# w_up copied to DRAM in bf16 early in the kernel, and loaded from that copy in the up phases

**Trace summary.** One profiled execution on the slowest core, in us unless ns is written; L12 is line 12 of the kernel. 1 busy time (PEld: TensorE's weight loads), 2 busy tenths in 40 slices (PEclk: granted clock), 3 DMA queues, 4 the chain that ended last, 5 costly groups with the idle time before them and its releaser, 6 DMA issues.

```text
span 1278.5 us, 22707 instructions; the slowest of 8 cores (1262.5 to 1278.5 us)
## 1 busy us (share of the span) xinstructions
PE 1074.6 (84%) x7006; PEld 543.6 (43%) x7006; DVE 580.8 (45%) x1433; ACT 370.6 (29%) x567; POOL 540.7 (42%) x648
## 2 busy tenths in 40 slices
PE   2697899999469989987434699989998999989995
PEld 0354555433235545554312344444444444445342
DVE  0242444434557778887438304740385027710122
ACT  0122222222025656665412232123212322123000
POOL 5274655121004433445215573337542773246332
PEclk9798999999579999998567799999999999989998
DMA  9889975874246768765998695129622872048001
GB/s 148 129 135 165 153 126 104 196 153 130 61 108 158 161 167 194 177 194 124 191 229 201 121 153 118 55 92 156 115 99 83 136 145 84 34 83 133 1 33 50
DMA packets 98756, 162.83 MB, mean 127 GB/s; under 512 B 12524, under 2 KB 54760, under 8 KB 97616
## 3 DMA queue, kind: packets, MB, share of 16 engines
q0 software_dynamic: 31952, 74.24, 36.3%
q1 hardware_dynamic: 64376, 78.73, 21.8%
q10 hardware_dynamic: 2312, 8.41, 1.6%
HBM read 195.68 MB, written 39.87 MB: 184 GB/s over the span
## 4 chain that ended last, share of the span: by engine, by line
PE 68%; DMA 10%; DVE 7%; issue 5%; POOL 5%; ACT 3%; POOLq 1%; SPq 1%; DVEq 0%; ACTq 0%
PE pp L1667 17%; PE pp L1642 17%; PE pp L574 12%; PE pp L550 6%; PE pp L1615 4%; DMA arenaX<-w_in 2%; PE pp L1277 2%; DMA ATT<-arenaY 2%; DMA arenaZ<-OL 2%; DMA arenaY<-c_cs 1%; PE pp L1656 1%; POOL arenaX L842 1%; DMA arenaX<-xt 1%; ACT arenaX L1354 1%; POOLq L447 1%
## 5 line engine op out<-in xcount | busy, mean ns | idle before, releaser
L574 PE MATMUL pp<-arenaX,arenaY 128*128 128x512 bf16 (+2 forms) x1080 | 248.0, 376 | 14.8 <-DMA arenaX<-w_in 9.9
L1642 PE MATMUL pp<-arenaY 128*128 128x512 bf16 x1024 | 234.7, 388 | 10.0 <-ACT arenaY L1722 9.2
L1667 PE MATMUL pp<-arenaX,arenaY 128*128 128x512 bf16 x1024 | 223.1, 379 | 0.0
L1911 POOL TENSOR_TENSOR arenaY<-arenaY 128x512 bf16<-128x512 f32 x128 | 132.4, 1034 | 118.1 <-ACT arenaY L1739 117.2
L1642 PEld LDWEIGHTS pp<-arenaY 128*128 128x128 bf16 x1024 | 99.1, 99 | 129.3 <-issue 21.1
L574 PEld LDWEIGHTS pp<-arenaX,arenaY 128*128 128x128 bf16 x1080 | 99.0, 100 | 129.0 <-issue 36.7
L1667 PEld LDWEIGHTS pp<-arenaX,arenaY 128*128 128x128 bf16 x1024 | 99.7, 98 | 118.4 <-issue 0.4
L1354 ACT ACTIVATE arenaX<-pp,negm 128x1024 bf16<-128x1024 f32 x96 | 107.3, 1118 | 122.4 <-PE pp L1277 109.6
L828 POOL TENSOR_TENSOR arenaY<-arenaY 128x256 bf16<-128x256 f32 (+4 forms) x76 | 47.2, 621 | 204.6 <-DVE arenaY L744 204.4
L1739 ACT ACTIVATE arenaY<-pp 128x512 f32<-128x512 f32 x128 | 76.5, 598 | 164.0 <-PE pp L1642 121.4
L550 PE MATMUL pp<-arenaY,arenaX 128*128 128x512 bf16 x384 | 89.2, 391 | 28.1 <-DMA arenaY<-xt 24.3
(11 more groups left out here) (199 smaller groups left out, 1457.0 us busy)
## 6 DMA issues: line engine op xcount, KB each, us to landing
arenaY<-w_up POOLq DMA_DIRECT2D x64, 512.0 KB, 6.5
arenaY<-xt POOLq DMA_DIRECT2D x49, 256.0 KB, 7.3
arenaX<-VV SPq DMA_DIRECT2D x69, 130.0 KB, 3.9
arenaX<-w_down POOLq DMA_DIRECT2D x8, 1024.0 KB, 9.6
arenaX<-w_in POOLq DMA_DIRECT2D x28, 256.0 KB, 15.9
arenaX<-xt POOLq DMA_DIRECT2D x26, 256.0 KB, 7.7
arenaZ<-xo SPq DMA_DIRECT2D x10, 512.0 KB, 5.1
y_p<-arenaZ ACTq DMA_DIRECT2D x10, 512.0 KB, 2.7
```

The lines of the kernel that those rows point to most:

```text
L574: ins = e.matmul(out[:, c0:512], lhsT=x_t[:, c, :], rhs=wj[j][:, c, c0:512], start=c == 0, stop=c == 7)
L1642: ins = e.matmul(ps[use % 4], lhsT=wup[rk % 4][:, k % 2, c, :], rhs=x1T[:, c, :], start=c == 0, stop=c == 7)
L1667: ins = e.matmul(ps[use % 4], lhsT=hT[:, c, t * 128:(t + 1) * 128], rhs=wdn[:, c, half * 512:(half + 1) * 512], start=c == 0, stop=c == 31)
L1911: e.tensor_tensor(out=hT[:, k, :], in0=relu_t[hk % 2], in1=relu_t[hk % 2], op=ALU.mult).then_inc(s_hT, 1)
```

**Old kernel.**

| what | value |
|---|---|
| time, median of 3 runs | 1283.43 us (1280.51 to 1290.99) |
| span of the profiled execution, slowest core | 1278.5 us |
| spans of the 8 cores | 1262.5 to 1278.5 us |
| PE busy | 1074.6 us (84%) |
| POOL busy | 540.7 us (42%) |
| DMA issued by GpSimd (q0, with casts) | 74.24 MB written, 36.3% of 16 engines |
| HBM read / written | 195.68 / 39.87 MB |
| chain that ended last | PE 68%, DMA 10%, DVE 7%, issue 5%, POOL 5%, ACT 3% |

**Reference program.**

```python
mix = einsum('bte,ed->btd', heads, w_out)
x1 = layernorm(ALPHA * x + mix, ln1_g, ln1_b)
h = square(relu(einsum('btd,df->btf', x1, w_up)))
ffn = einsum('btf,fd->btd', h, w_down)
return layernorm(ALPHA * x1 + ffn, ln2_g, ln2_b)
```

**Patch.** The 16 blocks of w_up are copied once, DRAM to DRAM with the cast, into a scratch tensor `WUB`: twelve behind the load of the sample rows' x, near the end of the first stage, and four in the attention stage, at heads 4, 12, 20 and 28 of 96. GpSimd waits for all 16 ahead of the first ring load. The 64 ring loads then read `WUB` (512 KB each) where they read `w_up` (1 MB each).

```diff
+    WUB = dscr("WUB", [16, 128, 2048], BF16).ap()
+    s_wub = sem("w_up_bf16_written")
...
             elif what == "load_x":
                 for k in x:
                     load_x(k)
+                if x == [32]:
+                    for k in range(12):
+                        up_to_bf16(e, k)
...
+    def up_to_bf16(e, k):
+        e.dma_start(out=WUB[k], in_=w_up[k]).then_inc(s_wub, 16)
...
                 pool_combine(e, ("qr", P_OWN + i))
+            if H in (4, 12, 20, 28):
+                up_to_bf16(e, 12 + H // 8)
...
-            e.dma_start(out=wup[k % 4].rearrange("p k c f -> p (k c f)"), in_=w_up[k % 16]).then_inc(s_wup[k % 4], 16)
+            e.dma_start(out=wup[k % 4].rearrange("p k c f -> p (k c f)"), in_=WUB[k % 16]).then_inc(s_wup[k % 4], 16)
...
         gate(0)
         gate(1)
+        e.wait_ge(s_wub, 256)
         for k in range(4):
             ring(k)
```

**After the run.** The edit cost 4.0% of the run time.

The changed kernel takes 1339.38 us (median; 1287.21 us for the kernel before beside it), a ratio of 1.0398 with a 95% interval of 1.036 to 1.0437: about 51 us slower.

The account below looks back on a forecast made before the run. The prediction took TensorE to bound the output stage from 717 us. It summed 8 + 3 + 1 - 5.5 = 6.5 us, less a little for slack, taking 1283.4 to 1288 us, 8 times in 10 between 1274 and 1303.

Parts of the forecast that it names:

- The output stage is bound by TensorE; bf16 loads give it nothing there: Output stage, from 717 us: TensorE busy 126.12 of 130 us, no product waits for w_up, so bf16 loads gain TensorE nothing.
- Sixty-four loads free about 90 us of engine time, nearly all off the path: Ring loads of w_up: each 0.52 MB block falls from about 3.3 to 1.9 us, freeing about 90 us.
- The entry to the output stage saves 5.5 us: Entry to output stage: four w_up blocks ahead of the OL tile, each 1.4 us cheaper, save about 5.5 us.
- The copies cost 3.3 us each: The w_up copies: 3.3 us each from the cast queue's time per MB; twelve make 40 us of all DMA engines.
- Sharing the engines should make the last stores about that much longer, once on the path: 8 us: End of first stage: the burst lengthens the last v stores by about one 7.77 us wait, costing 8 us.
- until about 340 us, past the end of the stage: First stage's end: the burst issued at 283 us plus existing DMA work keeps the engines occupied until about 340 us.
- The end of the stage and the decode rows behind the burst add about 3 us: Behind the burst: the stage's end, holding for the last stores, and the decode rows together add about 3 us.
- The four in the attention: 1 us: Attention stage: four copies spread over 90 us cost 1 us in all.
- The strongest way to the other side: Rival: stores interleave with the burst nearly undisturbed, only the output stage's entry changes, giving 1277 us; no separate chance given.

**Why the prediction was wrong.**

**The main cause of the loss.** Twelve copies issued at once near the end of the first stage hold all 16 DMA engines for about 60 us, 4.9 us a block, and the stage's last stores of k and v share the engines with them. The units of v have two buffers that come free only when their store has landed: VectorE waited 43.6 us and then 16.3 us for them on the slowest core, where one store had taken 7 us, and TensorE stood behind it. The attention starts 54.3 us later (mean of eight cores), and every stage after it is as long as before within 1 us. With only six blocks copied there it started 30.2 us later, with three 12.8 us: the loss follows the volume, block by block. With no burst the first stage was whole again (369.2 against 367.7 us), but all 16 copies spread over the attention made that stage 40.7 us longer. So this DMA time had no free place in either of the two stages tried. Whether more buffers for v would have helped was not tested.

**"The output stage is bound by TensorE; bf16 loads give it nothing there": right.** The up and down phases take 543.0 us with the bf16 loads and 543.3 us with the copies kept and the loads f32; the whole kernel took 1.0398 and 1.0377 of the time before.

**"Sixty-four loads free about 90 us of engine time, nearly all off the path": right,** 92.5 us by the share of the cast queue with f32 and with bf16 loads behind the same copies.

**"The entry to the output stage saves 5.5 us": wrong, 0.3 us** (86.2 to 85.9 us from the last score product to the first up product, mean of cores; kernels with f32 loads have 86.1 to 87.6 us there and those with bf16 loads 85.4 to 86.1, on average 0.9 us less). The prediction read the saving from a wait of 16.30 us on the chain, for the load of a tile of the attention's output (`OL`). The load did get faster. These are the issues of that load on core 3, from issue to landing, before the change and after it:

```profile
arenaZ<-OL SPq DMA_DIRECT2D x1, 256.0 KB, 16.3
...
arenaZ<-OL SPq DMA_DIRECT2D x1, 256.0 KB, 7.4
```

But of the 16.3 us VectorE had stood idle only 2.33 us, since it had other tiles to work on:

```profile
681.12 0.87 DVE L1785 BATCH_NORM_STATS2 gst<-arenaZ 128x6 f32<-128x128 f32 x4 [2.33 <-DMA arenaZ<-OL]
```

And the next tile's load goes out no sooner. SyncE's issues of OL on core 3 before the change:

```profile
664.73 0.32 SPq L1562 DMA_DIRECT2D arenaZ<-OL  x1
...
678.51 0.32 SPq L1562 DMA_DIRECT2D arenaZ<-OL  x1
```

and on the same core after it:

```profile
716.19 0.32 SPq L1572 DMA_DIRECT2D arenaZ<-OL  x1
...
729.98 0.32 SPq L1572 DMA_DIRECT2D arenaZ<-OL  x1
```

13.8 us apart both times. From the first of the two issues to the first up product it is 52.3 us before and 50.4 us after on this core. A wait on the chain was booked as if it could be shortened by its whole length; the idle time of the engine that waited was the most it could give.

**"The copies cost 3.3 us each", by the time per MB of the cast queue over the whole kernel: too low in the burst.** A block took 4.9 us of all engines there. The price was right for copies that go alone: a piece of a copy, 16 of which make a block, took 3.3 us on average when the copies were spread over the attention. In a burst of three blocks it took 3.2 us, in one of six 4.1 us and in one of twelve 4.5 us (means of all pieces on the eight cores), so the price rises with what is in flight. The estimate by the Trainium skill, "HBM Reference", section on specifications, is near the burst's: its share of 358 GB/s for a core would give 4.4 us for the 1.57 MB that a block reads and writes. The burst's 4.9 us are 321 GB/s. That the memory shared by the cores is the limit was not tested.

**"Sharing the engines should make the last stores about that much longer, once on the path: 8 us": the step that failed.** It doubled one store's time, as if a store got half of the engines' time. It gets half of their turns. The copy's packets are in turn a piece of 32 KB (4.9 us) and one of 4 bytes, 2.44 us on average. A v store's 128 packets are 8 for each engine if they spread evenly, and the bf16 store of the same unit stands ahead with 8 more: 16 x 2.44 = 39 us, an estimate, of the 49.9 us from the store's issue to its landing. Then the next stores stand behind the four k stores and land only when the burst is nearly over. So what came in place of 8 us was the length of the burst, 54.3 us at the start of the attention. The prediction itself held that the engines would be busy "until about 340 us, past the end of the stage", and should have let the stage end there. With the copies in pieces of 4 KB and 2 KB, and all else as changed, the kernel took 1.0327 and 1.0273 of the time before against 1.0398, so 9 and 16 us of the 51 hang on the size of the pieces. The rest stays at every size, and that it is the volume is shown by the bursts of three and six blocks. With 2 KB pieces the stores waited less, and then GpSimd's drain at the barrier ended 4.1 us after the last packet of its DMA queue, on every core.

**"The end of the stage and the decode rows behind the burst add about 3 us": right that they add little.** From the end of the drain to the start of the attention, which is the stage of the sample rows, it is 46.9 us before and 47.2 us after (means of cores), and the drain itself took 8.87 us in place of 8.22.

**"The four in the attention: 1 us": right,** 0.8 us (258.2 to 259.0), no more than kernels with the same attention differ (258.9 us in one with none of them). But it was no price per copy: sixteen, one every four heads, made the stage 40.7 us longer.

**"The strongest way to the other side", 1277 us with the stores undisturbed:** did not happen; only the spread copies left the stores alone, and paid elsewhere.

**What to carry to other kernels.**

Before moving DMA work from where it is free to "earlier", ask what it buys on the path: here 92.5 us of engine time were freed under a TensorE that never waited for them, so any price was too high. Price a burst as the time for which it fills the engines, and let every store whose landing frees a buffer, or ends a stage, land at its end; three blocks already cost 7.8 us of the kernel. If bulk must run beside small transfers that somebody waits for, small pieces help in part (2 KB pieces gave back 16 of the 51 us), and small doses more: four copies in the attention cost nothing that could be told, sixteen in the same stage 40.7 us. And do not take a wait on the chain for what it would give: of the 16.3 us for one load the waiting engine had been idle 2.33 us.

**What the runs showed of the hardware.**

- Two queues on the same DMA engines alternate one packet for one, as the profile counts packets, whatever their size: 60 to 61 (copies in 32 KB pieces), 267 to 268 (4 KB), 409 to 410 (2 KB), each in 10 us. The copies' 4-byte packets (30 of the 60, 30 of the 267) count as turns too. The share of time goes by packet length, and the small transfers lose.
- The copy itself gained nothing from pieces over 4 KB: by the MB and the share of q0 in these stretches a block took 4.9 us of 16 engines in 32 KB pieces, 4.7 us in 4 KB and 5.5 us in 2 KB pieces.
- A DRAM-to-DRAM copy with a cast of a contiguous block, 0.52 MB written, went as 16 pieces of 32 KB and 16 packets of 4 bytes (512 packets for 16 copies); padding each row by 64 bytes made it 128 pieces of 4 KB (112 packets more for each block).
- A 32 KB piece took longer the more copies were in flight on the eight cores: 3.2 us on average with three blocks at once, 4.1 us with six, 4.5 us with twelve, and 3.3 us with the copies spread.
- GpSimd's drain at the barrier took 8.22 us before, 8.46 us with three copies ahead of it, 8.71 us with six, 8.87 us with twelve in 32 KB pieces, and 8.54 us with twelve in 4 KB pieces. With twelve in 2 KB pieces it took 13.54 to 21.44 us and ended 4.1 us after the last packet of GpSimd's DMA queue on all eight cores, so it waits for GpSimd's DMAs when they are still under way.
